# Feed-forward column products of a two-block kernel split into two products of 64 contraction rows each, on the upper and lower half of the array

### What is the reference?

```python
# block 1 (FFN_HIDDEN = 2816)
gu = h @ w_ffn_in[l]                                  # [512, 1024] @ [1024, 5632]
f = (jax.nn.silu(gu[..., :FFN_HIDDEN]) * gu[..., FFN_HIDDEN:]) @ w_ffn_out[l]
x = layer_norm(ALPHA * x + gt2 * f, ln2_g[l], ln2_b[l])
# block 2 (D_FF = 2816)
gu = causal_dwconv(h @ w_ffn_up[l], ffn_conv_w[l])    # 3 taps along the tokens
g, up = jnp.split(gu, 2, axis=-1)
y = (jax.nn.gelu(g, approximate=True) * up) @ w_ffn_down[l]
x = x + rms_norm(y, norm_ffn_post[l])
```

### Which lines change?

The 24 products of a bank become 48: each takes 64 of the 128 contraction rows of a chunk. Those of rows 0 to 63 add into the old bank, those of rows 64 to 127 into a second one (4 to 7). ScalarE copies the second bank to SBUF, and VectorE adds it to the first bank in place; then the drain goes on as before. Two SBUF tiles for the copies and one semaphore are new.

```diff
+BY_ROWS = [f"up{block}_{m}" for block in (1, 2) for m in range(2, FT)]
...
             b.add((name, j), pair + j, unit=name if j == len(drains) - 1 else None, **drain)
+            if name in BY_ROWS:
+                b.add((name, j, "lower rows"), 4 + pair + j, act=1, signals=False)
...
+        def dense_by_rows(name):
+
+            (hi, lo), w = next_unit(name)
+            for j in range(2):
+                c = slice(P * j, P * j + P)
+                sums = [(name, j), (name, j, "lower rows")]
+                for x in sums:
+                    claim(pe, x)
+                for k in range(KC):
+                    for n, (l, r) in enumerate(((hi, act_hi), (hi, act_lo), (lo, act_hi))):
+                        for i, x in enumerate(sums):
+                            mm = pe.matmul(bank(x)[:], l[head_of(i), k, c], r[head_of(i), k, :],
+                                           start=k == n == 0, stop=(k, n) == (KC - 1, 2))
+                mm.then_inc(full_sem((name, j))[0], 1)
...
         for m in range(2, FT):
-            dense_feature(f"up1_{m}", 2)
+            dense_by_rows(f"up1_{m}")
...
         for m in range(2, FT):
-            dense_feature(f"up2_{m}", 2)
+            dense_by_rows(f"up2_{m}")
...
+        def copy_lower(name, j):
+
+            if name in BY_ROWS:
+                await_full(act, (name, j))
+                low = (name, j, "lower rows")
+                a.done(act.activation(lower_sums[j][:], bank(low)[:], ACT.Copy), drain(low, "act"))
+
         def ffn_first(m):
             convert()
             name = f"up1_{m}"
-            await_full(act, (name, 0))
+            copy_lower(name, 0)
+            await_sum(act, name, 0)
             a.done(act.activation(acc[:, 0:SEQ], bank((name, 0))[:], ACT.Silu), drain((name, 0), "act"))
+            copy_lower(name, 1)
             await_drained(act, (name, 1), "dve")
...
             for j in range(2):
-                await_full(act, (name, j))
+                copy_lower(name, j)
+                await_sum(act, name, j)
                 a.done(act.activation(pair[j], bank((name, j))[:], ACT.Copy, scale=col("cffn", 2 * 2 * FT + FT * j + m)),
                        drain((name, j), "act"))
...
+        def sum_rows(name, j):
+
+            if name in BY_ROWS:
+                await_full(dve, (name, j))
+                await_drained(dve, (name, j, "lower rows"), "act")
+                upper = bank((name, j))
+                tt(upper[:], upper[:], lower_sums[j][:], ALU.add, sem=S["summed"])
...
             name = f"up1_{m}"
+            for j in range(2):
+                sum_rows(name, j)
             await_full(dve, (name, 1))
...
             for j in range(2):
+                sum_rows(name, j)
                 await_full(dve, (name, j))
                 await_drained(dve, (name, j), "act")
```

More of the change, by code:

```diff
@@ L173, in __init__, with add @@
         self.shared = range(4, 8)
-    def add(self, name, bank=None, dve=0, act=0, unit=None, ada=None):
+    def add(self, name, bank=None, dve=0, act=0, unit=None, ada=None, signals=True):
         if bank is None:
@@ L179, in add @@
         before = {e: self.drains[e][bank] for e in self.drains}
-        if unit is None and ada is None:
+        if unit is None and ada is None and signals:
             self.fills[bank] += 1
@@ L545, in build @@
     hid_lo, e1 = place("hid_lo", [P, FT, SEQ], F32R, e1)
-    assert e1 <= nc.sbuf_usable_end, (e1, nc.sbuf_usable_end)
+    lower_sums = []
+    for j in range(2):
+        x, e2 = place(f"lower_sum{j}", [P, SEQ], F32, e1 + 4 * SEQ * j)
+        lower_sums.append(x)
+    assert e2 <= nc.sbuf_usable_end, (e2, nc.sbuf_usable_end)
     nxt = arena
@@ L605, in build @@
                              "zeroed", "cmp_scaled", "exp_done", "gate_ready", "o_ready", "upper_free", "y2_hi", "y2_lo", "squares_ready",
-                             "rms_ready", "rms_root", "x_rms_ready", "x_rms_root", "x_inverse", "conv1_ready", "gelu2", "prod2", "hid2_hi", "hid2_lo", "keys_part", "weight_ready", "inverse1", "added")}
+                             "rms_ready", "rms_root", "x_rms_ready", "x_rms_root", "x_inverse", "conv1_ready", "gelu2", "prod2", "hid2_hi", "hid2_lo", "keys_part", "weight_ready", "inverse1", "added", "summed")}
     def job(name):
@@ L637, in await_part, with await_sum @@
         eng.wait_ge(drained[by][b], before[by] + n)
+    def await_sum(eng, name, j):
+        if name in BY_ROWS:
+            eng.wait_ge(S["summed"], 2 * BY_ROWS.index(name) + j + 1)
+        else:
+            await_full(eng, (name, j))
     def half_of(x, k):
@@ L679, in build, with second_act @@
     row2_b, a2 = place("row2_b", [P, DM], F32, a2)
-    def second_act(act, a, convert, affine_half, square_x, root_x, scaled_x):
+    def second_act(act, a, convert, affine_half, square_x, root_x, scaled_x, copy_lower):
         act.wait_ge(load["strip0"], 16)
@@ L842, in second_act, with second_dve @@
             squares_of_rows("ff2", 1, t, rms_t2)
-    def second_dve(dve, d, ts, tt, stt, affine_lo_half, inverse_x):
+    def second_dve(dve, d, ts, tt, stt, affine_lo_half, inverse_x, sum_rows):
         V = dve
@@ L1055, in second_dve, with second_pe @@
             last_rows(t)
-    def second_pe(pe, three, next_unit, dense_feature, dense_token, dense_rows, dense_halves, fill):
+    def second_pe(pe, three, next_unit, dense_feature, dense_by_rows, dense_rows, dense_halves, fill):
         def compress_first(kv):
@@ L1628, in _ @@
                 convert()
-        second_act(act, a, convert, affine_half, square_x, root_x, scaled_x)
+        second_act(act, a, convert, affine_half, square_x, root_x, scaled_x, copy_lower)
     @block.vector
@@ L1990, in _ @@
             affine_lo_half("h3", half, "nmp")
-        second_dve(dve, d, ts, tt, stt, affine_lo_half, inverse_x)
+        second_dve(dve, d, ts, tt, stt, affine_lo_half, inverse_x, sum_rows)
     @block.tensor
@@ L2481, in _ @@
         for m in range(2, FT):
-            dense_feature(f"up1_{m}", 2)
+            dense_by_rows(f"up1_{m}")
         dense_rows("ff1", "down1", FT // 2, (hid_hi, hid_lo),
                    ready={n: (S["hid_ready"], 2 * n + 2) for n in range(FT // 2)})
-        second_pe(pe, three, next_unit, dense_feature, dense_token, dense_rows, dense_halves, fill)
+        second_pe(pe, three, next_unit, dense_feature, dense_by_rows, dense_rows, dense_halves, fill)
     ctx.close()
```

### Where does the old version spend its time?

The page is one execution under the profiler, slowest core; times in us unless marked ns, Lnnn a source line. Parts: engine busy times, 40 slices in busy tenths (PEclk is TensorE's granted clock), DMA queues, the critical chain, the costliest instruction groups (busy, mean ns, idle before and its releaser), DMA issues.

```text
span 1483.0 us, 22780 instructions
## 1 busy us (share of the span) xinstructions
PE 1393.3 (94%) x9482; PEld 1147.1 (77%) x9482; DVE 647.5 (44%) x1160; ACT 550.4 (37%) x820; POOL 495.4 (33%) x139
## 2 busy tenths in 40 slices
PE   4899999899979999999998989999999999998998
PEld 1687867785878888887887778888788888887886
DVE  2655676453466333431008615688344445453001
ACT  2435553232252323222113444555354343433122
POOL 1333233004224443433432221112233344343434
PEclk9999999997999999999998999999999999999999
DMA  9762264101213222232221610101221322222221
GB/s 356 190 152 82 83 229 172 60 3 58 86 57 114 86 99 101 85 114 95 105 88 57 261 57 29 58 30 58 72 86 58 114 86 91 108 85 100 96 75 57
DMA packets 24741, 147.93 MB, mean 100 GB/s; under 512 B 2716, under 2 KB 3868, under 8 KB 9024
## 3 DMA queue, kind: packets, MB, share of 16 engines
q1 hardware_dynamic: 19296, 130.96, 24.2%
q10 hardware_dynamic: 5344, 15.51, 3.8%
HBM read 141.74 MB, written 4.72 MB: 99 GB/s over the span
## 4 chain that ended last, share of the span: by engine, by line
PE 82%; DVE 10%; ACT 3%; issue 2%; POOL 2%; DMA 2%; SPq 0%; ACTq 0%; DVEq 0%; POOLq 0%
PE bank L2000 22%; PE bank L2001 22%; PE bank L2002 22%; PE bank L2259 6%; PE bank L1158 2%; DMA raw<-in_weights 2%; POOL weight_lo L1269 2%; PE bank L2166 1%; DVE act_lo L1642 1%; PE bank L1149 1%; PE bank L1140 1%; ACT weight_hi L1314 1%; DVE bank L1645 1%; DVE xres L1645 1%; DVE bank L1642 1%
## 5 line engine op out<-in xcount | busy, mean ns | idle before, releaser
L1269 POOL TENSOR_TENSOR weight_lo<-raw,weight_hi 128x2048 fp32r<-128x2048 f32 x98 | 445.3, 4544 | 831.2 <-ACT weight_hi L1314 831.1
L2000 PE MATMUL bank<-act_hi,weight_hi 128*128 128x512 f32 (+1 forms) x1136 | 434.8, 383 | 23.3 <-DVE act_lo L1642 7.7
L2002 PE MATMUL bank<-act_hi,weight_lo 128*128 128x512 f32 (+1 forms) x1136 | 425.3, 374 | 0.0
L2001 PE MATMUL bank<-act_lo,weight_hi 128*128 128x512 f32 (+1 forms) x1136 | 425.1, 374 | 0.0
L1314 ACT ACTIVATE weight_hi<-raw 128x2048 fp32r<-128x2048 f32 x98 | 185.2, 1891 | 401.2 <-PE bank L2002 391.3
L2000 PEld LDWEIGHTS bank<-act_hi,weight_hi 128*128 128x128 f32 x1136 | 216.6, 191 | 65.3 <-issue 15.7
L2002 PEld LDWEIGHTS bank<-act_hi,weight_lo 128*128 128x128 f32 x1136 | 216.1, 190 | 38.4
L2001 PEld LDWEIGHTS bank<-act_lo,weight_hi 128*128 128x128 f32 x1136 | 216.7, 191 | 34.6 <-issue 0.2
L2000 PE MATMUL bank<-weight_hi,hid_hi 128*128 128x512 f32 x352 | 137.8, 392 | 6.9 <-DVE acc L1645 4.7
L2002 PE MATMUL bank<-weight_hi,hid_lo 128*128 128x512 f32 x352 | 137.4, 390 | 0.0
L2001 PE MATMUL bank<-weight_lo,hid_hi 128*128 128x512 f32 x352 | 137.4, 390 | 0.0
(11 more groups left out here) (360 smaller groups left out, 1726.5 us busy)
## 6 DMA issues: line engine op xcount, KB each, us to landing
raw<-in_weights SPq DMA_DIRECT2D x120, 1024.0 KB, 4.6
w<-in_w ACTq DMA_DIRECT2D x2, 2048.0 KB, 10.5
bias_rows<-grow ACTq DMA_DIRECT2D x1, 2560.0 KB
xres<-in_x SPq DMA_DIRECT2D x4, 512.0 KB, 8.2
strip<-bias_rows ACTq DMA_DIRECT2D x1, 2048.0 KB, 9.1
out<-xres SPq DMA_DIRECT2D x3, 512.0 KB, 2.6
row_a<-in_ln_g ACTq DMA_DIRECT2D x2, 512.0 KB, 4.1
row_b<-in_ln_b ACTq DMA_DIRECT2D x2, 512.0 KB, 4.9
```

The costliest lines, as they stand in the source:

```text
L1269: pool.tensor_tensor(wlo[i % SPLIT][:, :size], raw[n % RAW][:, :size], whi[i % SPLIT][:, :size], ALU.subtract).then_inc(lo_ready, 1)
L2000: pe.matmul(o, l[0], r[0], start=first, stop=False)
L2001: pe.matmul(o, l[0], r[1], start=False, stop=False)
L2002: return pe.matmul(o, l[1], r[0], start=False, stop=last)
```

### How long did it take before?

| what | before |
|---|---|
| median of three runs | 1484.03 us (1481.9 to 1485.7) |
| the profiled execution's own time | 1484.83 us |
| its span | 1483.0 us |
| granted TensorE clock, mean | 0.978 |
| PE busy | 1393.3 us (94%) |
| PE weight loads busy | 1147.1 us (77%) |
| DVE busy | 647.5 us (44%) |
| ACT busy | 550.4 us (37%) |
| GpSimd busy | 495.4 us (33%) |
| PE share of the chain that ended last | 82% |
| PE idle before products with `hid_hi` | 6.9 us, of which 4.7 us for DVE writes of `acc` |
| one VectorE sum of a bank and an SBUF tile, 128x512 | 699 ns |

### Did it help?

The kernel needs nearly the same time, 0.47% more.

| what | before | after |
|---|---|---|
| median | 1485.58 us (16 runs) | 1492.37 us (16 runs) |
| ratio to before | | 1.0047, 95% interval 1.0033 to 1.0061 |
| the profiled execution's own time | 1484.83 us | 1488.72 us |
| its span | 1483.0 us | 1486.9 us |

The kernel became slower by 6.8 us (4.9 to 9.1 us by the interval).

The account below looks back on a forecast made before the run. The prediction took TensorE to bound both feed-forward column stages: 1484 us before, 0 for the pairs and 6 us for the drains at the stage ends gave 1490 us, 8 times in 10 between 1468 and 1516 us.

Parts of the forecast that it names:

- A pair of half-row products costs one whole product: Both feed-forward column stages, TensorE: a pair takes 226 ns, no gain or loss, about 435 us for all 1920 as before.
- The half may hide the 13 ns that a product takes beyond its 512 columns: First stage: weight loads overlap streaming, saving 12 us, so 1478 us, or 1470; chance of faster by over 0.3%: 0.29.
- Within a stage the longer drain is hidden: Second block: one unit's chain grows about 3.0 us, from 7.8 to some 10.8 us, under its products' 10.9 us.
- At the stage ends it is exposed: TensorE waits for the last unit's chain: copies, sums and hand-overs add about 3 us at each of two stage ends.

### Why was the prediction right?

The main cause of the measured +6.8 us (1485.58 to 1492.37 us) is the longer drain of the last unit of each feed-forward stage: the time from the last up-projection product to TensorE going on in the down-projection grew from 3.95 to 6.65 us in the first block and from 6.46 to 9.48 us in the second, together 5.7 us. The other 1.1 us (-0.8 to 3.4 by the interval) lies within the noise; part of it may be the granted clock, which fell behind the longer wait of the first block. With the last unit of each stage left whole, and all the others split, the kernel took 1487.86 us against 1487.62 us of the kernel before beside it, a ratio of 1.0001. The forecast was 1490 us with 1468 to 1516 us around it, made of no change on TensorE and 6 us at the stage ends.

- **A pair of half-row products costs one whole product: right.** The forecast took it from two float32 products of 64 rows in the kernel before that already started 0.01 us apart. In 100 us of the first stage 443 whole products ran before and 886 halves after. With the pairs alone, without the copies and sums, the kernel took 0.9988 (0.9966 to 1.0010) of the time before. The Trainium skill, TensorEngine Tiling (Array Packing), Key Properties, says that different tiles can execute weight loads and matmuls in parallel; this trace agrees, with 226 ns for a pair. The same page's Theoretical Speedup, up to 2x where the small dimension is at most 64, is the same fact seen from the other side: the halves run side by side, but a product that filled all 128 rows had no idle half to fill, so a split gains nothing.
- **The half may hide the 13 ns that a product takes beyond its 512 columns: did not happen.** The forecast named this as the way to a faster kernel, 1478 us or less. In the second stage two conversions on ScalarE, each released by the end of a unit, start at 1219.45 and 1230.33 us before, and at 1220.16 and 1231.04 us after: 10.88 us for a unit both times, so 226.7 ns for a product and for a pair. Nor does a half alone do better: with the products grouped by half, neighbours of one half also start 0.22 to 0.23 us apart.
- **Within a stage the longer drain is hidden: right.** In the second block the chain of one unit, from the conversion of the next weights to the high part of the result, grew from 7.83 us to 10.14 us, under the 10.88 us of the unit; 10.8 us had been forecast, 0.7 too many, because the value bank's copy (0.59 us) runs under the gate bank's taps. ScalarE still waits 0.74 us for each unit's end, where it waited 3.04 us before. Nineteen units with that load cost nothing, as the run with only the last one whole shows. This was the closest margin of the change.
- **At the stage ends it is exposed: right, with an offset inside the sum.** Forecast were 3 + 3 us; measured are 2.7 + 3.0 us. TensorE's waits show only 2.5 + 2.8 us of it, because 0.2 us each time goes into the switch from 64-row to 128-row products inside the wait. With whole products and the drain alone the same two times are 6.64 and 9.47 us, and the kernel took 1.0060 (1.0038 to 1.0082) of the time before. The forecast put two copies (0.63 us each), two sums (0.70 us each) and their hand-overs in series. In the second block that is not the path: the second copy is hidden under the first bank's taps, but the second bank's scaling (0.69 us), which ran right behind the first before, now waits for its sum and comes onto the path. The two nearly cancel, so that the 3 us came out right there was in part luck.
- **A term left out: the clock.** In the profile of the kernel before PE went on at the granted clock of 1.00 after 2.2 us of idle time in the first block; in that of the changed kernel, after 4.67 us, nine products started 0.43 instead of 0.23 us apart, 1.8 us. The Trainium skill, TensorE: Matmul & The Clock Gate, What's actually happening, tells of two levels, 1.2 and 2.4 GHz; the starts 0.43 and 0.23 us apart agree. Behind two later idle times, of the same length in both kernels, the changed one lost 1.7 and 1.6 us more in the same way. All three falls are in the three profiles with the long drain and in none of the three without it. From the first changed unit to the end the two profiles differ by 2.7 + 4.8 + 3.0 + 0.2 = 10.7 us (of which 6.8 us are made up for ahead of it, in a stretch that the change does not touch), where the medians say 6.8 us (4.9 to 9.1). So the drain's 5.7 us are shown, and the clock's share in a usual execution stays open.

The Trainium skill, TensorEngine Tiling (Array Packing), PSUM Bottleneck, warns that tiling speeds up TensorE but not the evacuation of PSUM. Here TensorE gained nothing and the evacuation doubled in banks, and the trace shows where it is paid: where the next stage wants a bank that is still being drained.

### What carries over to other kernels?

Splitting the contraction of a product that already fills all 128 rows gave no rate here, as the two halves together run at the pace of the whole (226 ns), and it needs a second bank, a copy and a sum. Such drain work is free as long as the chain of one unit is shorter than the unit's products (10.1 us in 10.9 us here) and is paid at the last unit (2.7 and 3.0 us), so price a drain change there: write down the steps in series between the last product and the bank that the next stage claims, before and after, as some added steps are hidden and some old ones come onto the path. Then ask what the longer idle time may do to the clock. Where a split is wanted for another reason, leave the last unit whole, and let neighbours in the queue use different halves: with one stage's products grouped by half, the kernel took 153 us more.

### What did the runs show of the hardware?

- Two fp32r products of 64 rows and 512 columns on the two halves of the array, each into its own bank of 128 partitions, run side by side at 226 ns for the pair; one half alone runs at the same 226 ns for each product. The number of instructions, twice that of before, does not show.
- The switch from 64-row to 128-row products takes PE about 0.2 us (here inside a wait, so it cost nothing): the last pair of stage 2 starts at 1350.23 us and the first whole products at 1350.55 and 1350.88 us, two steps of 0.32 and 0.33 us instead of 0.23 us. The Trainium skill, TensorEngine Tiling (Array Packing), Key Properties, says that a change of tiling mode drains the engine; the trace agrees.
- With the products grouped by half, TensorE still ran three products of one half beside the last three of the other at each change (three rows of x2, from 502.44 to 503.00 us), though the program issues the second half's only behind all of the first's.
- The granted clock of one stretch, 340 to 360 us into the span, was 0.63 in one execution and 1.00 in another; the first changed unit behind it starts at 448.74 us in the one and at 441.91 us in the other.
- Behind idle times of PE of the same length, 1.6 and 1.9 us, the granted clock stayed at 1.00 in three profiles and fell in three others (0.88 and 0.91 over the next 15 to 19 us in the changed kernel). The length of the idle time alone does not decide it.
